# Eight buffer copies begun in the second layer's projections, and another placement of the scatter pieces in a two-layer decoder step

## The chip, the core and the metric

The kernel runs on one core of a Trainium2 chip. Its metric is device time in microseconds (us) for one execution, as the median of several runs; less is better. All data are float32.

## What is computed

One inference step of a two-layer decoder for a prompt of 256 tokens and eight samples of four tokens each, 288 tokens together, 1,024 wide. Cut to what matters here:

```python
for layer in range(2):
    h = x @ w_in                      # q, k, v of two mixers, 512 columns each
    o_a = dilated_sliding_window_attention(...)     # the samples read 1,024 cached keys and values
    o_b = stick_breaking_attention(...)             # the samples read pages of cached keys and values
    x = layer_norm(alpha * x + rms_norms(o_a, o_b) @ w_o)
    new_swa_k_sample = concat(cache_swa_k, k_a)[:, 4:]     # the sliding buffers, moved on by 4 rows
    new_swa_v_sample = concat(cache_swa_v, v_a)[:, 4:]
    if layer == 0: f = (silu(x @ w_gate) * (x @ w_up)) @ w_down          # width 2,816
    else:                                                                # top 2 of 8 experts, width 3,584
        for e in range(8): f += gates[:, e] * ((silu(x @ we_gate[e]) * (x @ we_up[e])) @ we_down[e])
    x = layer_norm(alpha * x + f)
```

## The kernel before

The kernel is written engine by engine; semaphores order the engines. Weights and cache blocks pass through a ring of seven 2 MB slots, which SyncE (SP) fills in a fixed order: a load is issued when the slot's last reader has signalled.

**The copies.** Each sliding buffer is 1,020 rows to be moved from the old cache to the output, for 2 layers, keys and values, and 8 samples: 32 copies from DRAM to DRAM of 2,040 KB each. GpSimd (POOL) issues them by `shift(done, value)`, which waits for a semaphore of TensorE's progress: 22 are spread over the dense layer's gate and up products (`gu_done`), six follow the groups of the down product (`down_done`, L1139 and L1144 are its matmuls), and four more are issued at its end. The second layer's projections come next (L913, L915, L907: 17 units, counted in `proj_done`), and then its attention.

**The experts.** `expert_order` writes out one list of steps, `MOE_ORDER`, which TensorE, ScalarE and VectorE each walk through in this order. Tokens of an expert are gathered into blocks of 64 rows; 12 blocks, `b0` to `b11`, belong to the eight experts (of which three have 2, 3 and 2 blocks and five have one). The 3,584 columns are cut into four parts `p` (the last is half as wide), and `MOE_STEPS` lists 32 stages, each one expert and one part. Within a stage, for each of its blocks:

- `G` and `U`, the gate and up products (L1212), each into bank 4 or 5 in turn; ScalarE takes the exponential of `G` (L1473) and VectorE makes the swish from it (L1847 to L1849), and multiplies by `U` (L1872).
- `T`, four transposes of the hidden rows (L1203; L1211 after), which ScalarE copies to SBUF (L1480).
- `D`, the down product (L1223), accumulated over the four parts in a bank of its own.

Ahead of a block's first part there are `pick` (VectorE makes a selection matrix, L1769), `gather` (TensorE, L1190 and L1197) and `turn` (transposes, L1203). When a block's last `D` is done, ScalarE copies its rows out, and three `scatter` pieces (one for each tile of tokens, t = 0, 1, 2; L1230) put them back in token order: TensorE makes two matmuls, one for each half of the columns, and VectorE adds each half to the accumulator (L1881). There are 36 pieces. `scattered` decides where they stand in the list: before, one piece after each `G`, `U` or `D` as long as there are any, whatever comes next; what is left at the end follows the last `D`.

`gather`, `turn`, `T` and `scatter` share banks 6 and 7, the pair banks. Each use takes the next of the two in turn, and waits until the use two before has been read out:

```python
def pair_bank(u):
    if u >= 2:
        who, n = PB_FREED[u - 2]
        pe.wait_ge(added if who == "added" else pb_act, n)
    return bank(6 + u % 2)
...
    out = [pair_bank(u + h) for h in range(2)]      # a scatter piece: both waits come first
    for h in range(2):
        scatter_rows(out[h], pickT[b % 8], y_sb[Y_AT[b] % 3], t, h).then_inc(pb_full, 1)
```

So a `T` that follows a piece waits for VectorE's first addition of that piece, and a piece that follows a `T` waits for ScalarE's copy of that `T`.

Of the kernel before, what the change touches and what calls it, by code (L numbers as in the profile page):

```python
# [29 lines left out]
D = 1024  # L30
# [10 lines left out]
T = len(ROWS)  # L41
# [109 lines left out]
DENSE_CHUNKS = [(c, min(FPC, FF // P - FPC * c)) for c in range(-(-FF // CH))]  # L151
# [11 lines left out]
PROJ_UNITS = len(PROJ_STEPS)  # L163
# [100 lines left out]
STAGES = -(-MOE_CHUNKS // 2)  # L264


def interleaved(heavy, *lights):

    rest = [(pos, p) for pos in lights for p in range(STAGES)]
    n = len(lights)  # L270
    return [x for p in range(STAGES) for x in [(heavy, p)] + rest[n * p:n * p + n]]


MOE_STEPS = [(some, *x) for some in SETS for x in interleaved(*some)]


def blocks_of(pos):
    return [b for b, (q, _) in enumerate(BLOCK_LIST) if q == pos]
# [6 lines left out]
def scattered(steps):  # L285

    out, ready, fresh = [], [], []
    for step in steps:
        out.append(step)
        if step[0] in ("G", "U", "D"):  # L290
            out += ready[:1]
            ready = ready[1:] + fresh
            fresh = []
        if step[0] == "D" and MOE_STEPS[step[1]][2] == STAGES - 1:
            fresh = [("scatter", step[2], t) for t in range(T)]
    return out + ready + fresh


def expert_order():

    n = len(MOE_STEPS)
    after_first, mid, end = ([[] for _ in range(n + 2)] for _ in range(3))
    early = blocks_of(SETS[0][0])
    steps = [("pick", early[0]), ("gather", early[0]), ("turn", early[0])]
    for b in early[1:]:
        after_first[0] += [("pick", b), ("gather", b), ("turn", b)]
    for b in blocks_of(SETS[0][1]):
        after_first[0] += [("pick", b)]
        mid[0] += [("gather", b)]
        end[0] += [("turn", b)]  # L310
    for i, some in enumerate(SETS):
        first = MOE_STEPS.index((some, some[0], 0))
        places = [(first + 6, b) for pos in some[2:] for b in blocks_of(pos)]
        if i:
            before = MOE_STEPS.index((SETS[i - 1], SETS[i - 1][0], 0))
            places += [(before + 2 + k, b) for k, b in enumerate(blocks_of(some[0]) + blocks_of(some[1]))]
        for at, b in places:
            after_first[at] += [("pick", b)]
            mid[at] += [("gather", b)]
            end[at] += [("turn", b)]  # L320
    for at, (_, pos, p) in enumerate(MOE_STEPS):
        mine = blocks_of(pos)
        for x, b in enumerate(mine):
            steps.append(("G", at, b))
            if x == 0:
                steps += after_first[at]
        for x, b in enumerate(mine):
            steps.append(("U", at, b))
            if x:
                steps.append(("T", at, mine[x - 1]))  # L330
        steps += mid[at]
        for x, b in enumerate(mine):
            if x == max(0, len(mine) - 2):
                steps.append(("T", at, mine[-1]))
            steps.append(("D", at, b))
        steps += end[at]
    return scattered(steps)


MOE_ORDER = expert_order()  # L340


# [40 lines left out]
def hybrid_decode_step(nc, ins, outs):  # L383
    y_p, y_s, sbk_p, sbv_p, sbk_s, sbv_s, swk_p, swv_p, swk_s, swv_s = outs
    ctx = ExitStack()
    with ctx:
# [3 lines left out]
        def sem(name):  # L390
            return ctx.enter_context(nc.semaphore(name))
# [112 lines left out]
        proj_done, proj_free = sem("projections_done"), sem("projections_copied")  # L504
# [14 lines left out]
        down_done, ffn_added = sem("down_done"), sem("ffn_added")  # L519
# [20 lines left out]
        for u0, name in sorted((u0, name) for (_, name), u0 in tp_at.items()):  # L540
            if name == "att":
                tp_bank += [TP_BANK[x] for x in range(ATT_UNITS)]
            else:
                tp_bank += [(0, 1, 7)[x % 3] if name == "k" else x % 2 for x in range(2 if name == "merge" else 6)]
# [19 lines left out]
        for L in range(LAYERS):  # L564
# [8 lines left out]
            if L == 0:  # L573
                n = 0
# [7 lines left out]
                for c, m in DENSE_CHUNKS:  # L582
                    chunk((L, "d", c), CYCLE[L][n % NSLOT], wd[:, FPC * c:FPC * c + m, :], FPC,
                          (down_done, c + 1 if c < DOWN_WHOLE else DOWN_WHOLE + T))
                    n += 1
        loaded_at = {key: (slot, 16 * n) for key, slot, _, _, _, n in stream}
        moe_base, moe_used = list(loads), list(used)
        we = [ins[w].rearrange("o e (k p) f -> (o e) p k f", p=P) for w in ("we_gate", "we_up")]
# [71 lines left out]
        def _(sp):  # L660
# [8 lines left out]
            def load(n):  # L669
# [6 lines left out]
                sp.dma_start(dst, src).then_inc(w_loaded[slot], 16)  # L676

            names = {key: n for n, (key, *_) in enumerate(stream)}
            for n in range(6):
                load(n)  # L680
# [136 lines left out]
        @block.gpsimd  # L817
        def _(pool):


            copies = [(src[L].rearrange("b n h d -> b (n h d)"), dst[L].rearrange("b n h d -> b (n h d)"), b)
                      for L in range(LAYERS)
                      for src, dst in ((ins["cache_swa_k"], swk_s), (ins["cache_swa_v"], swv_s)) for b in range(NS)]

            def shift(done, value):
                src, dst, b = copies.pop(0)
                n = (PAST - DEC) * WID
                pool.wait_ge(done, value)
                pool.dma_start(dst[b, 0:n].rearrange("(a c) -> a c", a=240),
                               src[b, DEC * WID:PAST * WID].rearrange("(a c) -> a c", a=240)).then_inc(shifted, 16)  # L830

            for L in range(LAYERS):
                pool.wait_ge(proj_free, PROJ_COPIES * (L + 1))
                if L == 0:
                    pool.wait_ge(tables_in, 16 * 11)

                for g, (prompt, sample) in enumerate(((swk_p, None), (swv_p, None), (sbk_p, sbk_s), (sbv_p, sbv_s))):
                    for t in range(2):
                        pool.dma_start(prompt[L, 0, t * P:(t + 1) * P].rearrange("t h d -> t (h d)"), kv[:, t, g, :])\
                            .then_inc(stored_kv, 16)  # L840
                    if sample is not None:
                        pool.dma_start(sample[L].rearrange("b t h d -> (b t) (h d)"), kv[0:SAMPLE, 2, g, :])\
                            .then_inc(stored_kv, 16)
                for w, out in enumerate((swk_s, swv_s)):
                    for b in range(NS):
                        pool.dma_start(out[L, b, PAST - DEC:PAST].rearrange("t h d -> t (h d)"),
                                       kv[DEC * b:DEC * b + DEC, 2, w, :]).then_inc(stored_win, 16)
                if L == 0:
                    for n in range(DENSE_F):
                        shift(gu_done, 2 * n + 1)  # L850
                    for n in range(len(DENSE_CHUNKS)):
                        shift(down_done, n + 1)
                    assert len(copies) == 4
                    for n in range(4):
                        shift(down_done, len(DENSE_CHUNKS) - 1 + n % 2)
            pool.wait_ge(stored_kv, 16 * LAYERS * 10)
            pool.wait_ge(stored_win, 16 * LAYERS * 2 * NS)
            pool.wait_ge(shifted, 16 * LAYERS * 2 * NS)
# [1083 lines left out]
```

## Time and profile before

| | us |
|---|---|
| median of 3 runs | 2055.28 |
| lowest and highest | 2052.61 and 2057.0 |
| the profiled execution: its own time | 2056.99 |
| its span, first to last instruction | 2055.2 |
| TensorE busy in the span | 1891.3 |
| VectorE busy | 675.5 |
| ScalarE busy | 299.8 |

The profiled execution lies 1.7 us above the median; 1.8 us of its own time lie outside the span. In the rows below, L and a number is a line of the kernel; a time in square brackets is how long the engine had been idle just before, with what released it. The trace has two records for each float32 matmul, so a piece of two matmuls is "x4".

### The profile page before, as it was taken

The numbers are of one execution on the slowest core, as the hardware profiler recorded it, in microseconds if no ns is written. First come the engines' busy times: TensorE is split into PE (matmuls) and PEld (weight loads), VectorE is DVE, ScalarE is ACT, GpSimd is POOL, SyncE is SP. The second block draws the span as 40 slices with busy tenths as digits, with TensorE's granted clock in tenths as the row PEclk, the third lists the DMA queues.
The fourth block names the chain that finished last, engine by engine and source line by source line (L and its number), as shares of the span: only waits on it lengthen the run. The fifth ranks groups of instructions, "written<-read, shape, count | busy, mean of one in ns | idle before, by whom it ended". The sixth has DMA issues, their size and how long they took to land.

```text
span 2055.2 us, 23726 instructions
## 1 busy us (share of the span) xinstructions
PE 1891.3 (92%) x9458; PEld 884.3 (43%) x9458; DVE 675.5 (33%) x1057; ACT 299.8 (15%) x661; POOL 45.0 (2%) x88
## 2 busy tenths in 40 slices
PE   8998789999999998788899999999999999999993
PEld 4555335877435565234233333433333334333341
DVE  0155643434030255635322122341212223412225
ACT  0055231000000065130101000000001000000000
POOL 0020000000000010000000000000000000000000
PEclk9999889999999999787899999999999999999996
DMA  8497958999997497956489989996959599979970
GB/s 290 141 305 255 297 196 307 349 366 368 374 338 219 152 289 249 298 182 263 155 331 392 372 304 381 395 370 236 395 211 395 195 350 394 387 291 382 393 298 24
DMA packets 240562, 610.83 MB, mean 297 GB/s; under 512 B 13506, under 2 KB 16578, under 8 KB 237378
## 3 DMA queue, kind: packets, MB, share of 16 engines
q1 hardware_dynamic: 236482, 537.70, 72.7%
q0 software_dynamic: 3968, 71.57, 9.3%
q8 instruction: 78, 1.28, 0.3%
q14 instruction: 34, 0.28, 0.0%
HBM read 603.33 MB, written 72.74 MB: 329 GB/s over the span
## 4 chain that ended last, share of the span: by engine, by line
PE 82%; DVE 7%; DMA 5%; ACT 3%; issue 2%; SPq 1%; DVEq 0%; ACTq 0%
PE psum L1212 26%; PE psum L1223 13%; PE psum L1113 8%; PE psum L913 6%; PE psum L867 5%; PE psum L1144 4%; PE psum L915 3%; PE psum L1081 3%; PE psum L980 2%; DMA ring<-in_we_gate 2%; PE psum L1190 2%; PE psum L1230 2%; DMA ring<-in_we_down 2%; PE psum L1203 1%; PE psum L1036 1%
## 5 line engine op out<-in xcount | busy, mean ns | idle before, releaser
L1212 PE MATMUL psum<-ring,kv_or_h 128*64 128x512 f32 (+1 forms) x3072 | 591.7, 542 | 9.2 <-DMA ring<-in_we_gate 4.0
L1212 PEld LDWEIGHTS psum<-ring,kv_or_h 128*64 128x64 f32 x3072 | 225.5, 137 | 364.8 <-issue 336.4
L1223 PE MATMUL psum<-ring,kv_or_h 128*64 128x512 f32 x1344 | 299.8, 600 | 15.1 <-ACT kv_or_h L1480 12.1
L1847 DVE TENSOR_SCALAR q_or_o<-q_or_o 128x512 f32<-128x512 f32 (+1 forms) x48 | 18.9, 394 | 569.7 <-ACT q_or_o L1473 569.7
L1223 PEld LDWEIGHTS psum<-ring,kv_or_h 128*64 128x64 f32 x1344 | 94.9, 138 | 195.6 <-issue 174.8
L1113 PE MATMUL psum<-xT,ring 128*128 128x288 f32 (+2 forms) x768 | 174.2, 391 | 0.7 <-ACT xT L1321 0.7
L1113 PEld LDWEIGHTS psum<-xT,ring 128*128 128x128 f32 x768 | 140.0, 195 | 34.5 <-ACT xT L1321 1.0
L867 PE MATMUL psum<-ident,ring 128*128 128x128 f32 (+1 forms) x952 | 133.5, 288 | 19.9 <-ACT ring L1307 16.5
L1848 DVE RECIPROCAL q_or_o<-q_or_o 128x512 f32<-128x512 f32 (+1 forms) x48 | 141.7, 2953 | 1.7
L867 PEld LDWEIGHTS psum<-ident,ring 128*128 128x128 f32 (+1 forms) x952 | 106.9, 146 | 69.9 <-issue 37.6
L1307 ACT COPY ring<-psum 128x512 f32<-128x512 f32 (+1 forms) x240 | 122.4, 579 | 74.1 <-PE psum L867 73.8
L913 PE MATMUL psum<-ring,xT 128*128 128x512 f32 x256 | 116.8, 616 | 4.7 <-ACT xT L1321 4.7
L1473 ACT ACTIVATE q_or_o<-psum 128x512 f32<-128x512 f32 (+1 forms) x48 | 26.1, 544 | 427.5 <-PE psum L1212 427.5
L913 PEld LDWEIGHTS psum<-ring,xT 128*128 128x128 f32 x256 | 50.0, 198 | 67.7 <-issue 62.2
L1144 PE MATMUL psum<-ring,kv_or_h 128*128 128x512 f32 x176 | 78.2, 598 | 0.6 <-DVE kv_or_h L1741 0.6
L1881 DVE SCALAR_TENSOR_TENSOR o_or_acc<-psum,prompt_tab,o_or_acc 128x512 f32<-128x512 f32 (+1 forms) x72 | 50.5, 742 | 70.3 <-PE psum L1230 70.3
L1480 ACT COPY kv_or_h<-psum 128x512 f32<-128x512 f32 (+1 forms) x48 | 25.6, 533 | 324.8 <-PE psum L1203 324.7
L1872 DVE TENSOR_TENSOR xT<-xT,psum 128x512 f32<-128x512 f32 (+1 forms) x48 | 29.8, 621 | 127.5 <-PE psum L1212 127.5
L915 PE MATMUL psum<-xT,ring 128*128 128x288 f32 x256 | 62.7, 406 | 0.0
L1081 PE MATMUL psum<-ring,q_or_o 128*128 128x512 f32 x128 | 57.7, 607 | 0.0
L980 PE MATMUL psum<-ring 128*32 128x512 f32 (+1 forms) x512 | 57.2, 541 | 0.0
L915 PEld LDWEIGHTS psum<-xT,ring 128*128 128x128 f32 x256 | 48.6, 190 | 14.9 <-issue 1.9
(222 smaller groups left out, 1228.9 us busy)
## 6 DMA issues: line engine op xcount, KB each, us to landing
ring<-in_we_gate SPq DMA_DIRECT2D x56, 2048.0 KB, 15.5
ring<-in_we_up SPq DMA_DIRECT2D x56, 2048.0 KB, 16.7
ring<-in_we_down SPq DMA_DIRECT2D x56, 2048.0 KB, 18.0
ring<-in_cache_sb_k SPq DMA_DIRECT2D x128, 256.0 KB, 4.4
ring<-in_cache_sb_v SPq DMA_DIRECT2D x128, 256.0 KB, 4.2
out<-in_cache_swa_k POOLq DMA_DIRECT2D x16, 2040.0 KB, 11.5
out<-in_cache_swa_v POOLq DMA_DIRECT2D x16, 2040.0 KB, 12.5
ring<-in_w_in SPq DMA_DIRECT2D x12, 2048.0 KB, 20.4
```

Source lines behind the costliest of these rows:

```text
L867: last = pe.transpose(o, src, ident[0:src.shape[0], 0:src.shape[0]])
L913: last = pe.matmul(b, xTv[:, k, n * P:n * P + P], w[:, k, :], start=k == 0, stop=k == KD - 1)
L915: last = pe.matmul(b[:, 0:TOK], w[:, k, n * P:(n + 1) * P], xTv[:, k, :], start=k == 0, stop=k == KD - 1)
L980: last = pe.matmul(out, A["qblk"][g][:, m, a, s, :], keys, start=s == 0, stop=s == GSEQ - 1)
L1081: last = pe.matmul(b, qT[:, k, t * P:t * P + P], w[:, k, :], start=k == 0, stop=k == KD - 1)
L1113: last = pe.matmul(bank(2 + 2 * (f % 2) + a)[:, cols], w[:, k, j * P:(j + 1) * P], xTv[:, k, cols], start=k == 0, stop=k == KD - 1)
L1144: last = pe.matmul(bank(2 + 2 * t + h)[0:ROWS[t], :], hT[:, f, t * P:t * P + ROWS[t]], w[:, f % FPC, h * CH:(h + 1) * CH], start=f == 0, s ...
L1212: last = pe.matmul(b[BT * h:BT * h + BT, 0:width], x[:, k % FPC, k // FPC, :], moving, start=k == 0, stop=k == KD - 1)
L1223: last = pe.matmul(b[BT * h:BT * h + BT, :], hT_of[:, j, half, :], f[:, h * CH:(h + 1) * CH], start=first and half == 0 and j == 0, stop=f ...
L1307: act.copy(dst, src(tp(u))).then_inc(tp_free, 1)
L1848: steps.did(v.reciprocal(r, r))
L1881: v.scalar_tensor_tensor(acc, bank(6 + u % 2)[0:ROWS[t], :], gate_of[0:ROWS[t], t, b:b + 1], acc, ALU.mult, ALU.add).then_inc(added, 1)
```

## The change

Three things are changed. First, of the 32 copies 24 are issued up to the second group of the down product, and the other eight after units 1, 3, 5, ... 15 of the second layer's projections. Second, `scattered` places a ready piece just before a `T` (when a `U` or a `T` comes before it) and between a `T` and a `D`; in the last stage two pieces follow each of `G`, `U` and `D`; and if more than six are ready, one may follow any `G`, `U` or `D`. Third, in the first stage `U` of block `b0` comes straight after its `G`, ahead of the picks and the gather of `b1`.

```diff
 def scattered(steps):
     out, ready, fresh = [], [], []
-    for step in steps:
-        out.append(step)
-        if step[0] in ("G", "U", "D"):
-            out += ready[:1]
-            ready = ready[1:] + fresh
-            fresh = []
-        if step[0] == "D" and MOE_STEPS[step[1]][2] == STAGES - 1:
-            fresh = [("scatter", step[2], t) for t in range(T)]
+    end = len(MOE_STEPS) - 1
+    for here, following in zip(steps, steps[1:] + [None]):
+        out.append(here)
+        if here[0] in ("G", "U", "D"):
+            ready, fresh = ready + fresh, []
+        if here[0] == "D" and MOE_STEPS[here[1]][2] == STAGES - 1:
+            fresh = [("scatter", here[2], t) for t in range(T)]
+        before_turn = here[0] in ("U", "T") and following and following[0] == "T"
+        n = 2 if here[0] in ("G", "U", "D") and here[1] == end else int(before_turn or (here[0] == "T" and following[0] == "D"))
+        if len(ready) > 6:
+            n = max(n, int(here[0] in ("G", "U", "D")))
+        out += ready[:n]
+        ready = ready[n:]
     return out + ready + fresh
...
         mine = blocks_of(pos)
+        if at == 0:
+            steps += [("G", at, mine[0]), ("U", at, mine[0])] + after_first[at]
         for x, b in enumerate(mine):
-            steps.append(("G", at, b))
-            if x == 0:
+            if at or x:
+                steps.append(("G", at, b))
+            if at and x == 0:
                 steps += after_first[at]
         for x, b in enumerate(mine):
-            steps.append(("U", at, b))
+            if at or x:
+                steps.append(("U", at, b))
...
-                    for n in range(len(DENSE_CHUNKS)):
+                    for n in range(2):
                         shift(down_done, n + 1)
-                    assert len(copies) == 4
-                    for n in range(4):
-                        shift(down_done, len(DENSE_CHUNKS) - 1 + n % 2)
+                    for n in range(len(copies)):
+                        shift(proj_done, PROJ_UNITS + 2 * n + 1)
```

What this does to TensorE's list, at three places. The lines of the changed kernel are eight further on: L1198 and L1205 are the gather, L1211 transposes, L1220 `G` and `U`, L1231 `D`, L1238 a scatter piece. Adjacent matmuls of one line are one row.

The first stage (two blocks), before: `turn` of b0, `G` of b0, `gather` and `turn` of b1, then `G` of b1, `U` of b0 and `U` of b1 in one row.

```order
L1203 MATMUL psum<-ident,xT 128x128 x4
L1212 MATMUL psum<-ring,kv_or_h 64x512 x16
L1190 MATMUL psum<-x_tok,kv_or_h 64x512 x6
L1197 MATMUL psum<-ident,kv_or_h 128x128 x2
L1197 MATMUL psum<-ident,kv_or_h 128x32
L1203 MATMUL psum<-ident,xT 128x128 x4
L1212 MATMUL psum<-ring,kv_or_h 64x512 x48
```

The same place of the change:

```order
L1211 MATMUL psum<-ident,xT 128x128 x4
L1220 MATMUL psum<-ring,kv_or_h 64x512 x32
L1198 MATMUL psum<-x_tok,kv_or_h 64x512 x6
L1205 MATMUL psum<-ident,kv_or_h 128x128 x2
L1205 MATMUL psum<-ident,kv_or_h 128x32
L1211 MATMUL psum<-ident,xT 128x128 x4
L1220 MATMUL psum<-ring,kv_or_h 64x512 x32
```

`U` of b0 now stands ahead of the gather of b1. The second place is stage 12, the first with three blocks (b4, b5, b6); before, its pieces stand between `G` and `G` or `U` and `U`:

```order
L1212 MATMUL psum<-ring,kv_or_h 64x512 x32
L1230 MATMUL psum<-q_or_o,sb_probT 128x512 x2
L1212 MATMUL psum<-ring,kv_or_h 64x512 x16
L1230 MATMUL psum<-q_or_o,sb_probT 128x512 x2
L1212 MATMUL psum<-ring,kv_or_h 64x512 x16
L1230 MATMUL psum<-q_or_o,sb_probT 32x512 x2
L1212 MATMUL psum<-ring,kv_or_h 64x512 x16
L1203 MATMUL psum<-ident,xT 128x128 x4
L1212 MATMUL psum<-ring,kv_or_h 64x512 x16
L1203 MATMUL psum<-ident,xT 128x128 x4
L1223 MATMUL psum<-ring,kv_or_h 64x512 x16
L1203 MATMUL psum<-ident,xT 128x128 x4
```

The same stage of the change:

```order
L1220 MATMUL psum<-ring,kv_or_h 64x512 x80
L1238 MATMUL psum<-extra,sb_probT 128x512 x2
L1211 MATMUL psum<-ident,xT 128x128 x4
L1220 MATMUL psum<-ring,kv_or_h 64x512 x16
L1238 MATMUL psum<-extra,sb_probT 32x512 x2
L1211 MATMUL psum<-ident,xT 128x128 x4
L1238 MATMUL psum<-q_or_o,sb_probT 128x512 x2
L1231 MATMUL psum<-ring,kv_or_h 64x512 x16
L1211 MATMUL psum<-ident,xT 128x128 x4
L1238 MATMUL psum<-q_or_o,sb_probT 128x512 x2
L1231 MATMUL psum<-ring,kv_or_h 64x512 x32
```

Four pieces instead of three stand here, two of them just before a `T` and two between a `T` and a `D`. The third place is the last stage (31, one block, half as wide) and the end of the list, before:

```order
L1212 MATMUL psum<-ring,kv_or_h 64x256 x16
L1230 MATMUL psum<-q_or_o,sb_probT 128x512 x2
L1212 MATMUL psum<-ring,kv_or_h 64x256 x16
L1230 MATMUL psum<-q_or_o,sb_probT 128x512 x2
L1203 MATMUL psum<-ident,xT 128x128 x2
L1223 MATMUL psum<-ring,kv_or_h 64x512 x8
L1230 MATMUL psum<-q_or_o,sb_probT 32x512 x2
L1230 MATMUL psum<-q_or_o,sb_probT 128x512 x4
L1230 MATMUL psum<-q_or_o,sb_probT 32x512 x2
L1230 MATMUL psum<-extra,sb_probT 128x512 x4
L1230 MATMUL psum<-extra,sb_probT 32x512 x2
```

The same place of the change:

```order
L1220 MATMUL psum<-ring,kv_or_h 64x256 x16
L1238 MATMUL psum<-q_or_o,sb_probT 128x512 x4
L1220 MATMUL psum<-ring,kv_or_h 64x256 x16
L1238 MATMUL psum<-q_or_o,sb_probT 32x512 x2
L1238 MATMUL psum<-q_or_o,sb_probT 128x512 x2
L1211 MATMUL psum<-ident,xT 128x128 x2
L1238 MATMUL psum<-q_or_o,sb_probT 128x512 x2
L1231 MATMUL psum<-ring,kv_or_h 64x512 x8
L1238 MATMUL psum<-q_or_o,sb_probT 32x512 x2
L1238 MATMUL psum<-extra,sb_probT 128x512 x4
L1238 MATMUL psum<-extra,sb_probT 32x512 x2
```

Before, seven pieces follow the last `D`; now four do, and five stand inside the stage.

## Rows read from the trace of the kernel before

**Rows 1.** The page: the chain that ended last, shares of the span by engine.

```profile
PE 82%; DVE 7%; DMA 5%; ACT 3%; issue 2%; SPq 1%; DVEq 0%; ACTq 0%
```

**Rows 2.** TensorE's longest wait, 400 to 700 us: total us, times, longest.

```profile
PE psum L913 <- ACT xT L1321: 4.3, 2, 3.6
```

**Rows 3.** Windows: us, busy by engine; last columns granted clock, DMA share, GB/s.

```profile
600.00:625.00 25.00, 21.39 (x56) 9.57 (x55) 15.34 (x23) 1.64 (x6) 2.10 (x5) 0.86 1.00 336
675.00:700.00 25.00, 25.00 (x135) 15.06 (x134) 2.97 (x6) 0.00 (x0) 0.00 (x0) 1.00 0.00 1
```

**Rows 4.** SP's timeline: a key load of layer two; TensorE's first use of it.

```profile
699.54 0.34 SPq L711 DMA_DIRECT2D ring<-in_cache_swa_k  x1
...
730.86 1.53 PE L867 MATMUL psum<-ident,ring 128*128 128x128 f32 x12
```

**Rows 5.** First expert stage, TensorE's timeline: G of b0, gather and G of b1.

```profile
978.16 8.78 PE L1212 MATMUL psum<-ring,kv_or_h 128*64 128x512 f32 x32 [0.68 <-ACT kv_or_h L1466]
992.86 4.38 PE L1190 MATMUL psum<-x_tok,kv_or_h 128*64 128x512 f32 x12 [5.91 <-DVE kv_or_h L1769]
```

**Rows 6.** The same place, VectorE's timeline: the pick of b1, right behind the swish.

```profile
992.14 0.66 DVE L1769 TENSOR_SCALAR kv_or_h<-prompt_tab 128x128 f32<-128x128 f32 x3
```

**Rows 7.** A piece between two U (stage 6), TensorE's timeline.

```profile
1204.19 1.13 PE L1230 MATMUL psum<-q_or_o,sb_probT 64*128 64x512 f32 x4
1205.25 7.09 PE L1212 MATMUL psum<-ring,kv_or_h 128*64 128x512 f32 x32
```

**Rows 8.** One-block stages: T, D without a piece; T behind one; half width, both.

```profile
1249.13 0.66 PE L1203 MATMUL psum<-ident,xT 128*128 128x128 f32 x4 [0.79 <-DVE xT L1872]
1250.52 7.09 PE L1223 MATMUL psum<-ring,kv_or_h 128*64 128x512 f32 x32 [0.73 <-ACT kv_or_h L1480]
...
1320.96 0.63 PE L1203 MATMUL psum<-ident,xT 128*128 128x128 f32 x4 [1.00 <-DVE o_or_acc L1881]
...
1340.72 0.41 PE L1203 MATMUL psum<-ident,xT 128*128 128x128 f32 x2 [1.00 <-DVE o_or_acc L1881]
...
1572.61 0.44 PE L1203 MATMUL psum<-ident,xT 128*128 128x128 f32 x2 [0.52 <-DVE xT L1872]
```

**Rows 9.** Several-block stages: T, then D behind a T, unstopped; T behind a piece.

```profile
1386.88 0.66 PE L1203 MATMUL psum<-ident,xT 128*128 128x128 f32 x4
...
1402.67 7.52 PE L1223 MATMUL psum<-ring,kv_or_h 128*64 128x512 f32 x34
...
1805.69 1.29 PE L1203 MATMUL psum<-ident,xT 128*128 128x128 f32 x8 [1.00 <-DVE o_or_acc L1881]
```

**Rows 10.** TensorE waits for a load: at the start of stage 12, in 14.

```profile
1348.84 1.51 PE L1212 MATMUL psum<-ring,kv_or_h 128*64 128x512 f32 x6 [2.57 <-DMA ring<-in_we_gate]
...
1447.56 7.09 PE L1212 MATMUL psum<-ring,kv_or_h 128*64 128x512 f32 x32 [1.07 <-DMA ring<-in_we_up]
```

**Rows 11.** Last stage and end: TensorE's pieces; VectorE's additions for the first.

```profile
2001.90 1.13 PE L1230 MATMUL psum<-q_or_o,sb_probT 64*128 64x512 f32 x4
...
2013.20 1.05 PE L1230 MATMUL psum<-q_or_o,sb_probT 64*32 64x512 f32 x4
2015.89 1.13 PE L1230 MATMUL psum<-q_or_o,sb_probT 64*128 64x512 f32 x4 [1.64 <-DVE o_or_acc L1881]
...
2027.77 2.08 PE L1230 MATMUL psum<-extra,sb_probT 64*128 64x512 f32 x4 [1.63 <-DVE o_or_acc L1881]
...
2004.96 1.40 DVE L1881 SCALAR_TENSOR_TENSOR o_or_acc<-psum,prompt_tab,o_or_acc 128x512 f32<-128x512 f32 x2
```

**Rows 12.** An idle spell of TensorE, and two windows (columns as in rows 3).

```profile
614.32 10.10 PE L913 MATMUL psum<-ring,xT 128*128 128x512 f32 x16 [3.60 <-ACT xT L1321]
624.97 7.13 PE L913 MATMUL psum<-ring,xT 128*128 128x512 f32 x16
...
614.00:620.00 6.00, 5.68 (x7) 2.52 (x8) 1.62 (x3) 0.27 (x1) 0.00 (x0) 0.50 0.98 319
...
2024.00:2034.00 10.00, 6.07 (x12) 1.28 (x12) 3.35 (x5) 0.00 (x0) 0.00 (x0) 0.50 0.00 0
```

## Prediction

> **What bounds the kernel now.** I read the chain that ended last first: 82% of the span is TensorE itself, 7% VectorE and only 5% loads [rows 1]. So the time is what TensorE executes plus the places where it stands still, and each of the three edits has to be priced at the place where it touches TensorE. The waits of 400 to 700 us say what the copies can be worth: TensorE's longest wait there is 3.6 us for ScalarE, its waits for that line come to 4.3 us, and no load is in the list [rows 2], although the DMA engines are full at 600 to 625 us and idle at 675 to 700 us [rows 3]. The timeline of the experts then gives the price of every position of a scatter piece: behind a `G` or `U`, before a `T`, between `T` and `D`.
>
> **Edit 1, the copies: 0.** Eight copies leave the end of the down product for the projections. What the DMA engines carry more slowly before 625 us TensorE doesn't wait for [rows 2], so taking the copies away frees nothing on the path. Where they go, the engines have room [rows 3]. The last one is begun after unit 15, about 699.5 us, where SP begins the second layer's key loads; the load begun at 699.54 is first used at 730.86 [rows 4], a cover of 31 us. At the 336 GB/s of [rows 3] a copy of 2.04 MB, read and written, can hold up the loads by some 6 us. I take 0; bounds 0 and +6, the latter only if the cover were gone. The Trainium skill (DMA: Bandwidth & Descriptors, Issuing engines are not separate DMA queues) says that transfers begun by GpSimd and by SyncE run on the same 16 engines and interleave, whichever engine began them. The full share in [rows 3] agrees; by that rule alone the loads of the projections would gain, and the sum stays as it is because nothing waits for them.
>
> **Edit 2, `U` of b0 ahead of the gather of b1: -5.5.** Before, TensorE ends `G` of b0 at 986.9 and stands for 5.91 us until the pick of b1 [rows 5], which VectorE makes at 992.14, behind the swish of b0 [rows 6]. Now `U` of b0, 7.0 us (the later `U` in [rows 7] takes 7.09), fills this spell and ends at about 994.0. VectorE then multiplies (about 0.7) and makes the pick (0.66 [rows 6]), so the gather starts some 1.5 us after `U`. The spell shrinks from 5.91 to 1.5: -4.4. In addition the gather took 4.38 us [rows 5] in the stretch behind that spell; spells of this length have brought the lower of the clock's two levels [rows 12]. Without it the same matmuls would take no less than half, 2.2. Bounds -4.4 and -6.6, taken the middle, -5.5. Nothing swallows it: the loads of the next stages start when TensorE releases slots, so they move along.
>
> **Edit 3, the pieces in the waits: +11.7.** A piece behind a `G` or `U` costs its matmuls, 1.06 us from 1204.19 to 1205.25, and no wait [rows 7]. The price of a place is what it adds to these 1.06 us.
> - Before a `T`, one block: without a piece `T` waits 0.79 for VectorE's product; with one it waits 1.00 behind the piece, for the piece's first addition [rows 8]. The piece doesn't fill the wait, it lengthens it: +0.21. At half width 0.52 becomes 1.00: +0.48.
> - Before a `T`, two or three blocks: without a piece `T` doesn't wait, since its `U` lies a product back; behind a piece it waits 1.00 [rows 9]: +1.0.
> - Between `T` and `D`, one block: `D` waits 0.73 for ScalarE's copy of `T` [rows 8]. The piece needs the bank of that `T`, and both its bank waits come before its first matmul; so the piece waits the 0.73, and `D` follows at once: 0.
> - Between a `T` and the `D` of another block: that `D` doesn't wait before [rows 9]; the piece waits for the `T`'s copy: +0.73. No row shows this place; it is the code's wait with the nearest row's duration. Bounds 0 and +1.0.
>
> Counting the 27 pieces ahead of the last stage in the new list: five before a `T` of one block (5 x 0.21), two at half width (2 x 0.48), eight before a `T` in stages of several blocks (8 x 1.0), five between `T` and `D` of one block (0), six in front of other `D`s (6 x 0.73; one of them stands between two `T`s and pays both prices), and two behind a `G`: 14.4. In the old list six stand before a `T`: 0.42 + 0.96 + 2.0 = 3.4 (stages 6, 10, 11, 22, 23, 24). Difference +11.0. Two corrections: two pieces of b1 leave stage 11, where TensorE waits 2.57 for a load anyway [rows 10], for stage 12, +2.1; one leaves stage 12 for stage 13, where a wait of 1.07 for the next load [rows 10] swallows it, -1.1; and 0.3 is given back where a second `T` waited 0.2 before. Sum +11.7, most of it in stages 12 (+4.5), 18 (+2.7) and 24 to 26 (+3.4). Bounds: with +0.73 at 0, +7.3; with it at 1.0, +13.4.
>
> **The end: -1.** Nine pieces stand from the last `G` on. Before: 1.06, then 2.13 before the `T`, then seven after the last `D`, one each 2.7 us (2013.20 to 2015.89 [rows 11]) as each waits for the additions: 22.3. Now: 1.06; the second, right behind the first, needs both additions, which VectorE makes only after the swish (they end at 2006.4, 4.5 us after 2001.90 [rows 11]): 4.5; 2.7 and 2.1 before the `T`; 1.06 before `D`; four times 2.7: 22.3. So fewer pieces after the last `D` are worth nothing at one clock. But the clock: the last three pieces ran at half clock [rows 12], 2.08 us for one instead of 1.13 [rows 11], 3 us in all. With a shorter end this may not happen: -3. Against it stands the new spell of 3.4 us behind the first piece. A spell of 3.60 before 614.32 was followed by half clock and 10.10 us for matmuls whose next instance took 7.1 [rows 12]; one of 2.57 by none that shows in `G` of stage 12. I take -1, bounds -3 and +3.
>
> **Sum.** 0 - 5.5 + 11.7 - 1 = +5.2 on the profiled execution's 2056.99. That one lay 1.7 above the median, so the forecast is 2055.28 + 5.2 = 2060.5 us, +0.25%. About 0.2%, or 4.1 us, is what a measurement of this kernel can tell from no change.
>
> **The rivals.**
> - *Faster: the pieces do fill the waits.* If a piece ran while TensorE waited anyway, the seven before a `T` of one block would save 5 x 0.79 + 2 x 0.52, the five before a `D` 3 x 0.73 + 2 x about 0.5, and the waits of the old list would go: about -11.6 in place of +11.7, -18 in all, 2037 us. For it: the waits are there [rows 8]. Against it: the row with a piece shows 1.00 behind the piece. It decides from the point where edit 3 comes to less than +2.4; with half of that saving it gives 2049.
> - *No change: the loads pace the experts.* In [rows 10] TensorE waits for loads at several places. If the added waits fell into such spells more than I counted, say 5 of them, the sum is 0: 2055. Against it: loads are issued when TensorE releases a slot, so they get later with it.
> - *Much slower: the clock.* If the spells in the last stage and the shorter ones in stages 12, 18 and 24 bring half clock, as at 614 us [rows 12], at +3 for each fall: the end at +3 and two falls give +15, 2070; with one fall 2067. The Trainium skill (TensorE: Matmul & The Clock Gate, HAM oscillation) says that gaps in TensorE's work throttle its clock again and that the next matmuls start at the low rate. The windows of [rows 12] agree for a spell of 3.60 us; no run so far shows it for spells of 1 us between products of 7 us.
> - *The copies collide with the key loads* beyond their cover: +6, 2066.
>
> **How the numbers follow.** Forecast (sum between +1 and +9) 0.61; pieces fill the waits 0.11; loads pace 0.14; clock 0.11; collision 0.03. Of the forecast's 0.61, 0.40 lie above +4.1 and 0.21 below. Slower: 0.40 + 0.11 + 0.03 = 0.54; same: 0.21 + 0.14 = 0.35; faster: 0.11. The range leaves out the first rival and the far end of the clock's: 2053 to 2067; the likeliest case's own range is 2056 to 2064.
>
> **What would show it.** Right: in stages 12, 18 and 24 a `T` behind a piece waits 1.0 for VectorE, a piece between `T` and `D` waits 0.5 to 0.8 for ScalarE; the gather of b1 waits 1.5 us instead of 5.91; no load waits in the projections and the attention behind them; seven pieces' additions paced at 2.7 us, wherever they stand, in the last stage. Wrong: pieces that run without a wait of their own, a gather that still waits 4 us or more, half clock over the last `U` and `D`, or key units of layer two waiting for loads.

## The result and the profile after

The changed kernel takes 2066.2 us, the median of 6 runs (2061.86 to 2067.84), the kernel before 2056.41 in 6 runs beside them: a ratio of 1.0038, 95% interval 1.0022 to 1.0055, which is +4.5 to +11.3 us. It is slower by some 0.4%, and the forecast of +5.2 us lies in the lower part of that interval.

The profiled execution took 2066.99 us, its span is 2065.2 against 2055.2 before. The 10.0 us between the two traces come in three parts, read at three instructions of TensorE: the first expert `G` starts 5.6 us earlier (972.57 for 978.16 [rows 5]), from there to the first piece of the last stage it takes 11.8 us longer (2008.07 - 972.57 = 1035.5 for 2001.90 - 978.16 = 1023.7 [rows 5, 11]), and from that piece to the last one 3.8 longer (33.4 us, below, for 29.6). The chain that ended last is still TensorE:

```profile
PE 82%; DVE 8%; DMA 4%; ACT 3%; issue 2%; SPq 1%; DVEq 0%; ACTq 0%
```

**The projections.** TensorE's list of waits, 400 to 720 us, begins as in [rows 2], with no load in it, and at 675 to 700 us, where the DMA engines were idle [rows 3], they now carry copies:

```profile
PE psum L921 <- ACT xT L1329: 4.3, 2, 3.6
...
675.00:700.00 25.00, 25.00 (x129) 13.99 (x128) 4.57 (x8) 0.00 (x0) 1.47 (x3) 1.00 0.68 254
```

**The first stage.** TensorE's timeline, to set beside [rows 5]: `G` and `U` of b0 in one row, the gather of b1, `G` and `U` of b1, the next gather.

```profile
972.57 15.53 PE L1220 MATMUL psum<-ring,kv_or_h 128*64 128x512 f32 x64 [0.67 <-ACT kv_or_h L1474]
989.48 2.94 PE L1198 MATMUL psum<-x_tok,kv_or_h 128*64 128x512 f32 x12 [1.37 <-DVE kv_or_h L1777]
...
994.50 13.95 PE L1220 MATMUL psum<-ring,kv_or_h 128*64 128x512 f32 x64 [0.68 <-ACT kv_or_h L1474]
1008.38 0.66 PE L1211 MATMUL psum<-ident,xT 128*128 128x128 f32 x4
```

And two rows of before that [rows 5] doesn't have, the three products behind its gather and the `T` behind them:

```profile
999.32 22.44 PE L1212 MATMUL psum<-ring,kv_or_h 128*64 128x512 f32 x96 [0.67 <-ACT kv_or_h L1466]
1021.69 0.66 PE L1203 MATMUL psum<-ident,xT 128*128 128x128 f32 x4
```

From the first `G` to that `T` it was 43.5 us and is 35.8: -7.7. The spell gave 4.5 (1.37 for 5.91), the gather 1.4 (2.94 for 4.38), and the four products take 29.5 for 8.78 + 22.44 = 31.2, another 1.7. Before, the granted clock was 0.76 from 985 to 999 us and 0.57 from 999 to 1003, so the start of the 22.44 ran at the lower level too; here the second row of products, 13.95, ran at the full one.

**The waits in the expert stages.** The lists of TensorE's waits from 1010 to 2000 us (total us, times, longest), first of before, its three rows that bear on `T` and `D`:

```profile
PE psum L1223 <- ACT kv_or_h L1480: 11.6, 17, 0.7
PE psum L1203 <- DVE xT L1872: 8.2, 13, 0.8
PE psum L1203 <- DVE o_or_acc L1881: 5.9, 6, 1.0
```

The same of the changed kernel; L1238 is the piece, waiting for the copy of a `T` (0.61 us at half width, 0.77 to 0.82 elsewhere):

```profile
PE psum L1211 <- DVE o_or_acc L1889: 14.7, 15, 1.0
PE psum L1238 <- ACT kv_or_h L1488: 8.6, 11, 0.8
PE psum L1231 <- ACT kv_or_h L1488: 8.3, 12, 0.7
PE psum L1211 <- DVE xT L1880: 5.6, 9, 0.8
```

25.7 us have become 37.2: +11.5, in 15 `T`s behind a piece and 11 pieces behind a `T`. Stage 12 shows both, each with its row: 1.00 behind a piece, 0.82 in front of the piece, and the `D` behind it without a wait.

```profile
1373.20 1.13 PE L1238 MATMUL psum<-extra,sb_probT 64*128 64x512 f32 x4
1375.33 0.63 PE L1211 MATMUL psum<-ident,xT 128*128 128x128 f32 x4 [1.00 <-DVE o_or_acc L1889]
...
1384.94 0.63 PE L1211 MATMUL psum<-ident,xT 128*128 128x128 f32 x4 [0.98 <-DVE o_or_acc L1889]
1386.38 1.13 PE L1238 MATMUL psum<-q_or_o,sb_probT 64*128 64x512 f32 x4 [0.82 <-ACT kv_or_h L1488]
1387.44 7.09 PE L1231 MATMUL psum<-ring,kv_or_h 128*64 128x512 f32 x32
```

**The clock in the expert stages.** Windows of 100 us; the third column from the right is the granted clock. Before, two of the nine from 1100 to 2000 us are below 1.00, at 0.98 each. Now six are, and their missing shares come to 16 us for 4:

```profile
1200.00:1300.00 100.00, 94.43 (x487) 36.21 (x483) 18.89 (x20) 7.17 (x15) 0.00 (x0) 0.97 0.90 336
1300.00:1400.00 100.00, 89.34 (x432) 34.30 (x434) 34.76 (x36) 6.05 (x11) 0.00 (x0) 0.98 0.87 328
1400.00:1500.00 100.00, 97.32 (x449) 32.94 (x447) 27.64 (x27) 6.26 (x11) 0.00 (x0) 0.98 0.89 336
...
1600.00:1700.00 100.00, 92.31 (x450) 34.49 (x448) 17.95 (x18) 6.02 (x11) 0.00 (x0) 0.98 0.72 269
1700.00:1800.00 100.00, 95.65 (x528) 38.96 (x524) 34.05 (x40) 7.26 (x15) 0.00 (x0) 0.98 1.00 375
1800.00:1900.00 100.00, 94.44 (x422) 31.22 (x424) 23.08 (x23) 4.72 (x8) 0.00 (x0) 0.95 0.82 310
```

So the 11.8 us are -7.7 (first stage), +11.5 (these waits), -1.0 (load waits, 8.7 before and 7.7 now), and 9.0 that no wait explains. The clock, with 12 us more missing, can cover them, since TensorE stands still for a part of the time at the lower level; that it does is worked out here from one profile, and the later profiles below bring it down to some 3.5 us.

**The last stage.** TensorE's timeline, to set beside [rows 11]:

```profile
2008.07 1.13 PE L1238 MATMUL psum<-q_or_o,sb_probT 64*128 64x512 f32 x4
2012.67 1.36 PE L1238 MATMUL psum<-q_or_o,sb_probT 64*128 64x512 f32 x4 [3.48 <-DVE o_or_acc L1889]
2013.97 5.08 PE L1220 MATMUL psum<-ring,kv_or_h 128*64 128x256 f32 x32
...
2025.04 2.08 PE L1238 MATMUL psum<-q_or_o,sb_probT 64*128 64x512 f32 x4 [0.61 <-ACT kv_or_h L1488]
2027.04 5.36 PE L1231 MATMUL psum<-ring,kv_or_h 128*64 128x512 f32 x16
...
2041.48 1.92 PE L1238 MATMUL psum<-extra,sb_probT 64*32 64x512 f32 x4 [1.62 <-DVE o_or_acc L1889]
```

The second piece waits 3.48 for both additions of the first. `U` then takes 5.08 us, and further on a piece takes 2.08 and `D` 5.36; the granted clock is 0.66 in the windows around both:

```profile
2013.00:2018.00 5.00, 5.00 (x28) 2.42 (x26) 1.41 (x2) 0.00 (x0) 0.00 (x0) 0.66 0.00 0
2023.00:2033.00 10.00, 8.62 (x26) 2.39 (x26) 2.69 (x4) 0.92 (x2) 0.00 (x0) 0.66 0.01 2
```

### The profile page after: what moved, and what is told of

Same layout as the page of the kernel before. It is cut to its first block, busy times and chain, and to the rows that moved or that the text cites. A ratio compares the mean times of both kernels' runs of the same rounds, so it can differ in the third digit from the quotient of the medians.

```text
span 2065.2 us, 23726 instructions
## 1 busy us (share of the span) xinstructions
PE 1895.0 (92%) x9458; PEld 885.0 (43%) x9458; DVE 676.5 (33%) x1057; ACT 299.0 (14%) x661; POOL 44.9 (2%) x88
## 4 chain that ended last, share of the span: by engine, by line
PE 82%; DVE 8%; DMA 4%; ACT 3%; issue 2%; SPq 1%; DVEq 0%; ACTq 0%
PE psum L1220 26%; PE psum L1231 14%; PE psum L1121 8%; PE psum L921 5%; PE psum L875 5%; PE psum L1152 4%; PE psum L923 3%; PE psum L1089 3%; PE psum L988 2%; DMA ring<-in_we_gate 2%; PE psum L1238 2%; PE psum L1198 2%; DMA ring<-in_we_down 2%; PE psum L1211 1%; PE psum L1044 1%
## 5 line engine op out<-in xcount | busy, mean ns | idle before, releaser
L1220 PE MATMUL psum<-ring,kv_or_h 128*64 128x512 f32 (+1 forms) x3072 | 590.3, 543 | 8.2 <-DMA ring<-in_we_gate 4.5
L1220 PEld LDWEIGHTS psum<-ring,kv_or_h 128*64 128x64 f32 x3072 | 228.2, 138 | 360.1 <-issue 332.4
L1231 PE MATMUL psum<-ring,kv_or_h 128*64 128x512 f32 x1344 | 307.9, 614 | 11.3 <-ACT kv_or_h L1488 8.3
L1231 PEld LDWEIGHTS psum<-ring,kv_or_h 128*64 128x64 f32 x1344 | 96.6, 141 | 206.5 <-issue 191.1
L1121 PEld LDWEIGHTS psum<-xT,ring 128*128 128x128 f32 x768 | 137.4, 190 | 34.5 <-ACT xT L1329 1.0
L1211 PE MATMUL psum<-ident,xT 128*128 128x128 f32 x216 | 36.7, 289 | 23.8 <-DVE o_or_acc L1889 15.7
## 6 DMA issues: line engine op xcount, KB each, us to landing
out<-in_cache_swa_k POOLq DMA_DIRECT2D x16, 2040.0 KB, 11.8
out<-in_cache_swa_v POOLq DMA_DIRECT2D x16, 2040.0 KB, 10.9
```

What stands on the lines that cost most here:

```text
L1121: last = pe.matmul(bank(2 + 2 * (f % 2) + a)[:, cols], w[:, k, j * P:(j + 1) * P], xTv[:, k, cols], start=k == 0, stop=k == KD - 1)
L1211: last = pe.transpose(b[:, j * P:(j + 1) * P], src[:, j * P:(j + 1) * P], ident[:, :])
L1220: last = pe.matmul(b[BT * h:BT * h + BT, 0:width], x[:, k % FPC, k // FPC, :], moving, start=k == 0, stop=k == KD - 1)
L1231: last = pe.matmul(b[BT * h:BT * h + BT, :], hT_of[:, j, half, :], f[:, h * CH:(h + 1) * CH], start=first and half == 0 and j == 0, stop=f ...
```

## The experiments

Each ratio is to the kernel before, measured beside it. Single times spread more than in the first comparison (the kernel before: 2048.73 to 2064.04 beside the first four kernels, 2051.59 to 2061.68 beside the next four), so the intervals are what counts.

**One edit at a time.** Four kernels: the copies alone (the third part of the diff), the first stage alone (the second part), the pieces alone (the new `scattered`), and copies and first stage without the pieces.

```diff
 copies alone
...
+                    for n in range(len(copies)):
+                        shift(proj_done, PROJ_UNITS + 2 * n + 1)
 first stage alone
...
+            steps += [("G", at, mine[0]), ("U", at, mine[0])] + after_first[at]
...
 pieces alone
...
+        n = 2 if here[0] in ("G", "U", "D") and here[1] == end else int(before_turn or (here[0] == "T" and following[0] == "D"))
```

> Only the eight copies are moved. Theory of the prediction: 0 on the path, the time within 1.5 us of the kernel before, about 2056.4. In the trace of the whole change the experts began 5.6 us earlier than before. If the copies give that (TensorE keeps its full clock at 613 us, since ScalarE's work there ends at another moment, or loads arrive sooner), this run shows the first G of the experts at about 972.6 instead of 978.2 and the whole run is 3 to 6 us faster, about 2051 to 2053; if the first G stands at 978 +- 1.5, the 5.6 us are a matter of the execution.

> Only U of b0 is moved ahead of the gather of b1. Theory of the prediction: -5.5 (bounds -4.4 and -6.6), about 2051. The trace of the whole change showed -7.7 between the first G and the T of b0: the spell 1.37 and the gather at 2.94. If that size belongs to the edit, this run takes about 2048.7; if it came from the clock of that one execution, 2050 to 2052. Rival, something later in the expert stages swallows it (loads pace): no change, 2056.

> Only the pieces are placed anew. Theory of the prediction: the waits of the pieces alone, +11.7 with -1 at the end, about 2067. Theory of the clock: the waits cost +11.7, the added spells bring the lower clock for stretches in the expert stages, some 8 us more, and the end costs +4: +19 to +24, 2075 to 2080, with six or more stretches at half clock between 1000 and 1980 us, where the kernel before has two. Rival, the extra time of the whole change came from edits 1 and 2 (the stages begin at another moment, and the clock falls for that): this run then shows +10 to +12 and no more than three such stretches.

> The whole change without the new placement of the pieces. Theory that the pieces cost all that is lost: -5.5 to -7.7 from the first stage, and 0 to -5.6 from the copies: 2043 to 2051, faster than both kernels, with two or three stretches at half clock in the expert stages. Rival, edits 1 and 2 shift the clock: 2054 or more, with six or more such stretches.

| | median, us | ratio, 95% interval | in us of 2057.1 |
|---|---|---|---|
| copies | 2058.25 | 1.0007 (0.9993 to 1.0022) | +1.4 (-1.4 to +4.5) |
| first stage | 2050.28 | 0.9967 (0.9950 to 0.9983) | -6.8 (-10.3 to -3.5) |
| pieces | 2071.25 | 1.0069 (1.0053 to 1.0085) | +14.2 (+10.9 to +17.5) |
| copies and first stage | 2053.0 | 0.9979 (0.9968 to 0.9990) | -4.3 (-6.6 to -2.1) |

The three parts add up to +8.8, the whole change measured +7.8. The copies are worth nothing that can be told, and their first `G` stands at 977.42 us, near 978.16 [rows 5], so the 5.6 us ahead of the experts aren't theirs. The first stage has the spell and the gather of the whole change again:

```profile
993.86 2.94 PE L1194 MATMUL psum<-x_tok,kv_or_h 128*64 128x512 f32 x12 [1.37 <-DVE kv_or_h L1773]
```

Its time lies between the two sizes expected. Copies and first stage together come 2 us above the range expected, but are faster than both kernels, so the pieces, the end included, cost all that the change loses and more: +12.1 from 0.9979 to 1.0038.

Alone, the pieces cost +14.2, between the first two expectations and above the +10 to +12 of the third: in their trace the waits for `T`, `D` and piece are 38.0 us (+12.3), the load waits 7.5 (-1.2), the last stage takes 33.5 us from first to last piece (+3.9), and only four windows are below 1.00, 0.98 each. The clock theory, with its six or more stretches, is not what this run shows; nor is the third, with no more than three.

**The last stage with the old placement.**

```diff
-        n = 2 if here[0] in ("G", "U", "D") and here[1] == end else int(before_turn or ...)
+        n = int(before_turn or (here[0] == "T" and following[0] == "D"))
+        if here[0] in ("G", "U", "D", "T") and here[1] == end:
+            n = int(here[0] != "T")
-        if len(ready) > 6:
+        if len(ready) > 6 and here[1] != end:
```

> The whole change, but in the last stage one piece after G and one after U, D and the rest behind, as in the kernel before. The prediction had the new last stage at -1, so by it this kernel takes about 2067. The traces had it at +3.9, both in the whole change and with the pieces alone, of it some 3 to 4 us half clock over U, D and a piece: by that 2062 (-4). Its first piece should be followed by U without the spell of 3.48 us, and U and D run at full clock.

2064.03 us, 1.0036 (1.0013 to 1.0058): by time alone it can't be told from the whole change, and neither 2062 nor 2067 is shown by it. By its trace it can: `U` and `D` of the last stage, at full clock (1.00 from 2008 to 2019 us), take

```profile
2008.20 3.67 PE L1222 MATMUL psum<-ring,kv_or_h 128*64 128x256 f32 x32
...
2014.86 3.65 PE L1233 MATMUL psum<-ring,kv_or_h 128*64 128x512 f32 x16 [0.52 <-ACT kv_or_h L1490]
```

for 5.08 and 5.36 in the whole change, and the stretch from first to last piece is 31.4 us for 33.4. With the piece at 2.08 for 1.13 the lower clock costs 1.4 + 1.7 + 0.95, some 4 us there; a part comes back, because here the last five pieces run at 1.9 to 2.1 us, there two. So 2.0 us of the end are what the old placement saves in the trace.

**Each half waits for its own bank.** Done to the whole change; the second bank's wait no longer stands ahead of the first matmul.

```diff
-                    out = [pair_bank(u + h) for h in range(2)]
                     for h in range(2):
-                        scatter_rows(out[h], pickT[b % 8], y_sb[Y_AT[b] % 3], t, h).then_inc(pb_full, 1)
+                        scatter_rows(pair_bank(u + h), pickT[b % 8], y_sb[Y_AT[b] % 3], t, h).then_inc(pb_full, 1)
```

> The whole change, but each half of a piece waits only for its own bank, just before its matmul, in place of both waits ahead of both matmuls. Theory of the prediction (a piece between T and D can't fill the wait because its second bank is that of the T): the first half, 0.53 us, now runs in that wait, 11 places x -0.5 = -5; a T behind a piece waits as before, for the first addition; and in the last stage the halves follow the additions one by one, 0.7 us each, so a piece takes 1.4 to 1.7 in place of 2.7 where several follow each other, -4 to -8 more: 2053 to 2058. Rival, the waits for VectorE and ScalarE are set by something else (their queues), and nothing changes: 2064 to 2067.

2056.0 us, 0.9994 (0.9983 to 1.0006): the whole loss is made good, as expected, but not for the reason given for the eleven places. A piece between `T` and `D` does start at once, and yet `D` comes hardly earlier: 2.40 us after the start of the `T`, for 1387.44 - 1384.94 = 2.50 in the changed kernel.

```profile
1387.99 0.63 PE L1211 MATMUL psum<-ident,xT 128*128 128x128 f32 x4 [0.99 <-DVE o_or_acc L1888]
1388.64 1.82 PE L1238 MATMUL psum<-q_or_o,sb_probT 64*128 64x512 f32 x4
1390.39 7.09 PE L1231 MATMUL psum<-ring,kv_or_h 128*64 128x512 f32 x32
```

Two shorter windows on this row and on that of the changed kernel say why (x2 are two records):

```profile
1388.64 1.09 PE L1238 MATMUL psum<-q_or_o,sb_probT 64*128 64x512 f32 x2
```

```profile
1386.38 0.70 PE L1238 MATMUL psum<-q_or_o,sb_probT 64*128 64x512 f32 x2 [0.82 <-ACT kv_or_h L1488]
```

One half alone takes 1.09 us with its two records one behind the other. Where both halves may start together, two records take 0.70 and all four 1.13: the halves, which use 64 rows of the array each, run side by side. So splitting them gains 0.1 a place, 1 us in all, and not 5. The list of waits alone would mislead here: the 8.6 us of the piece are gone from it, but the pieces run longer by nearly as much. The Trainium skill (TensorEngine Tiling (Array Packing), Key Properties) says that different tiles of the array can execute matmuls in parallel; these rows agree. What else it gained: the last stage takes 29.3 us for 33.4, though `U` still takes 5.36 at half clock behind a spell of 2.82. And two windows of the expert stages are below 1.00, for six in the first profile of the changed kernel and four in two more (below); with the old last stage, which keeps the bank waits, three are. How much of the 9 us belongs to the edit and how much to such a difference of the clock isn't shown.

**No piece ahead of a `T`, and both.** First stage changed, copies as before, old placement except that outside the last stage nothing stands ahead of a `T` or a gather; then the same with a wait for each half.

```diff
...
         if step[0] in ("G", "U", "D"):
-            out += ready[:1]
-            ready = ready[1:] + fresh
+            turn_next = following and following[0] in ("T", "gather", "turn") and step[1] != len(MOE_STEPS) - 1
+            n = 0 if turn_next else 1
+            out += ready[:n]
+            ready = ready[n:] + fresh
...
```

> The first stage changed as in the whole change, the copies as before, and the old placement of the pieces with one exception: no piece stands ahead of a T or of a gather, except in the last stage. By the prices of the prediction the six such pieces of the old list cost 3.4 us; the first stage alone measured 2050.3: so about 2047, faster than both kernels. Theory of the clock: fewer spells, so no more stretches at half clock than the kernel before has. Rival, those pieces cost nothing: 2050.

> As the kernel with no piece ahead of a T, and each half of a piece waits only for its own bank. The difference is then the end alone: seven pieces behind the last D, 2.7 us each, at 1.4 to 1.7: -7 to -9, partly lost where half clock lasts, so 2038 to 2042. Rival, VectorE's additions or the half clock set the pace anyway: 2045 to 2047.

2048.83 us, 0.9969 (0.9955 to 0.9983), and 2045.6 us, 0.9948 (0.9928 to 0.9968), 10.7 us faster than the kernel before. The second has the lowest median of all, but its interval overlaps those of the first and of the first stage alone (0.9950 to 0.9983). The first, expected at 2047 with a rival at 2050, isn't told from the first stage alone (0.9967) by its time: the waits of `T` and `D` ahead of the last stage fell by 3.1 us, as the prices said, to

```profile
PE psum L1229 <- ACT kv_or_h L1486: 11.6, 17, 0.8
PE psum L1209 <- DVE xT L1878: 11.0, 18, 0.8
PE psum L1218 <- DMA ring<-in_we_gate: 6.6, 3, 4.3
```

but the load waits rose from 8.7 to 11.4, the `gate` loads' alone from 4.0 to 6.6. In this trace the loads take most of the gain; in two more profiles of the kernel before (below) the load waits are 9.8 and 10.2, so a part of the rise may belong to the execution. In the second the expectation of -7 to -9 at the end failed: from the first piece of the last stage to the end of the last one it takes 28.8 us for 32.4, -3.6. A piece behind the last `D` takes 2.1 us for 2.7, but the last three, at half clock, take 8.80 together without a wait, so TensorE itself is the bound there.

```profile
2017.15 1.69 PE L1236 MATMUL psum<-q_or_o,sb_probT 64*128 64x512 f32 x4 [0.41 <-DVE o_or_acc L1886]
...
2021.71 8.80 PE L1236 MATMUL psum<-extra,sb_probT 64*128 64x512 f32 x12
...
2021.00:2030.00 9.00, 8.82 (x13) 2.35 (x12) 4.51 (x7) 0.00 (x0) 0.00 (x0) 0.50 0.01 2
```

**The same kernels again.** Two more profiles of the changed kernel (2068.95 and 2069.13 us) and two of the kernel before (2053.72 and 2057.17, and 2066.77 in a further execution without a profile), one execution each; no ratio is taken from them, only their traces are used.

> The changed kernel, profiled once more. Theory of the clock (each added wait brings its own stretch at half clock): the same seven stretches at half clock in the expert stages at the same instructions, and 999 us from the third gather to the first piece of the last stage. Rival, the stretches fall elsewhere or are fewer in another execution, so only the waits belong to the change: two to five stretches, and 991 to 996 us.

> The changed kernel, a third profile: as for the second. The last stage from its first piece to the last one should take 33.4 us again, since U, a piece and D fall to half clock behind the spell of 3.5 us (the prediction's bound was +3 on 29.6).

> The kernel before, profiled once more. If the stretches at half clock belong to its instructions: two in the expert stages, 979.6 us from the third gather to the first piece of the last stage, 29.6 us from there to the last piece. Rival, they vary by execution: none to four, 976 to 983 us, and 29.6 to 31.4 at the end.

> The kernel before, a third profile: as for the second. The first G of the experts stood at 978.2 us in the first profile, at 972.6 in the changed kernel's; if that difference is one of executions, some profile of the kernel before shows it near 972, or one of the changed kernel near 978.

The start of the experts varies with the execution: the first `G` of the changed kernel stands at 977.09 and 977.23 this time, and in one profile of the kernel before it stands where it stood in the first of the changed one:

```profile
971.37 8.66 PE L1212 MATMUL psum<-ring,kv_or_h 128*64 128x512 f32 x32 [0.68 <-ACT kv_or_h L1466]
```

The last stage, from first to last piece, takes 33.3 and 33.4 us in the changed kernel, 31.4 and 29.6 before. The clock in the expert stages varies too: from the first `G` to the first piece of the last stage it is 1033.0 and 1032.9 us for 1035.5 in the first profile, with four windows below 1.00 in each. Of the 9.3 us over the 1023.7 of before, the first stage gives -7.6, the waits of `T`, `D` and piece +12.5 (38.2), the load waits +0.9 and +0.6 (9.6 and 9.3), and some 3.5 are left for the clock. So the added waits come back in every profile, the 9.0 of the first don't. One dip is in all three profiles of the changed kernel, in stage 24; this is the second:

```profile
1802.09 0.63 PE L1211 MATMUL psum<-ident,xT 128*128 128x128 f32 x4 [1.00 <-DVE o_or_acc L1889]
1803.54 1.97 PE L1238 MATMUL psum<-q_or_o,past_bias 64*128 64x512 f32 x4 [0.82 <-ACT kv_or_h L1488]
...
1797.00:1812.00 15.00, 11.42 (x42) 3.37 (x39) 4.91 (x7) 1.17 (x2) 0.00 (x0) 0.72 0.85 324
```

The kernel with the old last stage has the same list of instructions up to there and runs this place at full clock, its piece at 1.13; so does the profile of the pieces alone (granted clock 1.00 in the same window):

```profile
1801.47 0.63 PE L1213 MATMUL psum<-ident,xT 128*128 128x128 f32 x4 [1.00 <-DVE o_or_acc L1891]
1802.92 1.13 PE L1240 MATMUL psum<-q_or_o,past_bias 64*128 64x512 f32 x4 [0.82 <-ACT kv_or_h L1490]
...
1797.00:1812.00 15.00, 11.39 (x54) 3.85 (x52) 4.90 (x7) 1.17 (x2) 0.00 (x0) 1.00 0.86 320
```

## Why the prediction was right, and where its sizes were off

- **Copies, 0:** right. +1.4 (-1.4 to +4.5) alone, and no load wait behind them. The bound of +6 did not come.
- **First stage, -5.5:** right in kind, too small in the trace. The spell fell to 1.37 (forecast 1.5) and the gather to 2.94 (above the 2.2 of the lower bound), but the products beside it gained 1.7 at the clock, which the term left out: -7.7. The time, -6.8 (-10.3 to -3.5), holds both. In the trace of the first stage alone the gather and the spell are the same, 2.94 and 1.37.
- **Pieces, +11.7:** right, place by place. `T` behind a piece waits 0.92 to 1.00 in 15 places; a piece behind a `T` waits 0.82 at full width, for the inferred 0.73. The waits of `T`, `D` and piece rose by 11.5 in the first profile, by 12.5 in two more and by 12.3 with the pieces alone. The load waits (7.7, 9.6 and 9.3, and 7.5 with the pieces alone) show no steady difference from the 8.7, 9.8 and 10.2 of before.
- **The end, -1:** this is the step that failed, "I take -1, bounds -3 and +3". At one clock the two ends are equal, as worked out. But in all four profiles with the new last stage (three of the whole change, one of the pieces alone) it takes 33.3 to 33.5 us, for 29.6 to 31.4 in the three of before: +2 to +4. The spell of 3.48 was forecast and its half clock stood in the bounds; it should have been the forecast, since the one row of such a length on record [rows 12] had it. Half clock over the last `U` and `D` is also what the prediction named as a sign of being wrong, and this sign came.
- **The sum, +5.2:** with the measured end it would have been +8 to +10; the time says +7.8 (+4.5 to +11.3). The pieces alone, forecast +10.7, measured +14.2 (+10.9 to +17.5): the end makes the difference. That +5.2 lies inside the interval is in part luck: the first stage gained 2.2 us more in the trace than forecast, the end lost 3 to 5 more, and the lower clock in the expert stages, some 3.5 us in two profiles and up to 9 in the first, isn't in the sum at all.
- **The rivals.** That the pieces fill the waits fell: they lengthen them. The loads don't pace this change, but in the trace of the kernel with no piece ahead of a `T` they take most of the gain. The clock came in part, surely in the last stage. In the expert stages the share of the clock that is missing in these windows is no clear mark of the new pieces: 16, 11 and 11 us in the three profiles of the whole change, but 6 with the old last stage and 8 with the pieces alone, against 4, 2 and 2 before and 8 and 6 with the first stage changed and the old pieces (without and with the copies). The waits may bring it, and at one place a dip stands behind them in three profiles; that they cause it isn't shown. The Trainium skill (TensorE: Matmul & The Clock Gate, A second HAM failure mode: psum-queue depth-cycling) describes short idle spells between groups of matmuls that make the clock oscillate; stage 24 agrees in three profiles and disagrees in the one of the old last stage and in that of the pieces alone. What decides between them stays open.

## What to carry to other kernels

A gap in the timeline is only room for work that doesn't need the resource the gap waits for. Here the piece and the `T` share two banks in turn, so a piece put into the wait of a `T` starts a longer one; price each place by the row that has work in it, not by the length of the empty gap. Work that is independent, like `U` of b0 ahead of the gather, fills its gap whole: 0.9967 of the time before by itself. Together with one wait for each bank and no piece ahead of a `T` it gave the lowest median, 0.9948, though the intervals don't tell the two apart. And one profile is one execution: what a clock takes in it has to come back in a second one before it is put down to the change.

## What the runs showed of the hardware that was not expected

- Two matmuls of 64 rows each run side by side: 1.13 us for both, 1.09 for one alone. Letting one go ahead saves 0.1 us and not half.
- The same program keeps or loses TensorE's full clock from one execution to the next: behind an equal spell of 3.60 us the next projection took 10.10 us at half clock in the first profile of the kernel before [rows 12], 10.08 in its third and 7.13 in its second; in the changed kernel 7.13 in the first and 10.07 and 10.06 in the others. Over all fourteen profiles it took 7.13 in four. In three of these the first `G` of the experts stands at 971 to 973 us, in the ten others at 976 to 981; the fourth, with no piece ahead of a `T` and a wait for each half, stands at 985.6, so this spell alone doesn't set it.

```profile
612.29 7.13 PE L921 MATMUL psum<-ring,xT 128*128 128x512 f32 x16 [3.60 <-ACT xT L1329]
```
